# The last norm and the store of a two-block model in one stage, with the squares on two engines and one transfer for each tile

**Trace summary.** One profiled execution on the slowest core, in us unless ns is written; L12 is line 12 of the kernel. 1 busy time (PEld: TensorE's weight loads), 2 busy tenths in 40 slices (PEclk: granted clock), 3 DMA queues, 4 the chain that ended last, 5 costly groups with the idle time before them and its releaser, 6 DMA issues. The chain is left out here.

```text
span 3108.6 us, 32433 instructions
## 1 busy us (share of the span) xinstructions
PE 2678.0 (86%) x11370; PEld 1817.1 (58%) x11370; DVE 1900.2 (61%) x3882; ACT 1276.5 (41%) x2760; POOL 670.3 (22%) x638
## 2 busy tenths in 40 slices
PE   6997777898888877799999998898997786899997
PEld 6974657334444332255555554797784355678886
DVE  5767736767777677777777776555645554433323
ACT  2213423544444354555566554443243253222221
POOL 2320000443443443434443444000000100000000
PEclk9996788999999999999999999899996998999999
DMA  5950014999999999999999999454220001123321
GB/s 202 326 189 1 1 71 146 414 418 402 420 421 417 409 411 421 418 407 418 419 413 417 411 419 409 150 184 136 90 68 3 36 1 68 68 97 101 100 97 61
DMA packets 131107, 750.80 MB, mean 242 GB/s; under 512 B 17296, under 2 KB 17824, under 8 KB 64624
## 3 DMA queue, kind: packets, MB, share of 16 engines
q0 software_dynamic: 81824, 575.43, 45.5%
q1 hardware_dynamic: 49120, 173.30, 16.2%
HBM read 746.57 MB, written 2.10 MB: 241 GB/s over the span
## 5 line engine op out<-in xcount | busy, mean ns | idle before, releaser
L1568 PE MATMUL peer_y<-rows,diag 128*128 128x512 f32 x2048 | 997.7, 614 | 174.5 <-ACT diag L1548 163.2
L1522 DVE CUSTOM_DVE_ANT_0 rows<-rows,hidden 128x1024 f32<-128x1024 f32 x512 | 627.6, 1226 | 373.3 <-DMA rows<-in_peer_table,experts 369.8
L1509 POOL DMA_INDIRECT rows<-in_peer_table,experts x512 | 589.9, 1152 | 1035.5 <-PE peer_y L1568 790.8
L1568 PEld LDWEIGHTS peer_y<-rows,diag 128*128 128x128 f32 x2048 | 363.4, 192 | 590.1 <-ACT diag L1548 296.9
L1545 ACT ACTIVATE hid<-hid 128x1 f32<-128x1 f32 x512 | 102.7, 201 | 542.8 <-DVE hid L1522 536.4
L2022 DVE TENSOR_TENSOR piece_w_low<-piece_raw,piece_w_high 128x1024 fp32r<-128x1024 f32 x132 | 160.9, 1223 | 102.2 <-ACT piece_w_high L2017 102.2
L1548 ACT ACTIVATE diag<-ident,hid 128x128 f32<-128x128 f32 x512 | 205.6, 402 | 16.7
L2017 ACT ACTIVATE piece_w_high<-piece_raw 128x1024 fp32r<-128x1024 f32 x132 | 138.6, 1052 | 108.7 <-PE u_bank L151 77.6
L2144 DVE TENSOR_TENSOR silu<-silu,u_bank 128x256 f32<-128x256 f32 (+1 forms) x44 | 24.4, 555 | 227.8 <-PE u_bank L151 227.8
L1546 ACT ACTIVATE hid<-hid,gates 128x1 f32<-128x1 f32 x512 | 150.8, 295 | 16.6
L409 ACT ACTIVATE proj_w_high<-proj_raw 128x1024 fp32r<-128x1024 f32 (+2 forms) x57 | 57.7, 1014 | 229.3 <-PE proj_bank L151 229.3
(11 more groups left out here) (502 smaller groups left out, 5849.5 us busy)
## 6 DMA issues: line engine op xcount, KB each, us to landing
ada<-in_w_ada POOLq DMA_DIRECT2D x96, 384.0 KB, 5.0
piece_raw<-in_ffn_w_gate SPq DMA_DIRECT2D x44, 512.0 KB, 3.5
piece_raw<-in_ffn_w_up SPq DMA_DIRECT2D x44, 512.0 KB, 4.4
piece_raw<-in_ffn_w_down SPq DMA_DIRECT2D x44, 512.0 KB, 3.5
query_raw<-in_peer_w_query SPq DMA_DIRECT2D x32, 512.0 KB, 6.3
early_raw<-in_ffn_w_gate SPq DMA_DIRECT2D x22, 512.0 KB
early_raw<-in_ffn_w_up SPq DMA_DIRECT2D x22, 512.0 KB
early_raw<-in_ffn_w_down SPq DMA_DIRECT2D x22, 512.0 KB
```

The costliest lines, as they stand in the source:

```text
L1509: pool.indirect_dma_start(self.rows[:, b, :], None, self.table, bass.IndirectOffsetOnAxis(ap=self.experts[:, unit % self.SETS, n % TOPK:n ...
L1522: dve.tensor_tensor_reduce(out=self.rows[:, b, 0:D], in0=self.rows[:, b, 0:D], in1=self.hidden[:, tile, :], scale=1.0, scalar=0.0, op0=ALU ...
L1568: last = pe.matmul(self.y[self.bank(tile)][:, c * BANK:(c + 1) * BANK], self.diag[:, b, :], self.rows[:, b, D + c * BANK:D + (c + 1) * BAN ...
```

**Starting point.**

| what | value |
|---|---|
| time, median of 3 runs | 3113.13 us (3107.24 to 3114.97) |
| the profiled execution's own time | 3110.44 us |
| its span in the trace | 3108.6 us |
| PE (TensorE) busy | 2678.0 us (86%) |
| DVE (VectorE) busy | 1900.2 us (61%) |
| ACT (ScalarE) busy | 1276.5 us (41%) |
| POOL (GpSimd) busy | 670.3 us (22%) |
| DMA | 750.80 MB, mean 242 GB/s |
| last `x` addition of the feed-forward stage starts | 3088.80 us, takes 0.69 us |

**Computes.**

```python
def second_block(x, c, positions, ...):
    c_act = jax.nn.silu(c)
    for l in range(DEPTH):
        ...
        h = modulate(rmsnorm_2(x, norm_ffn2[l]), sh3, sc3)
        x = x + 0.5 * g3[:, None, :] * swiglu(h, ffn2_w_gate[l], ffn2_w_up[l], ffn2_w_down[l])
    return rmsnorm_2(x, norm_final)
```

**Modification.**

`norm_rows` and `store` are replaced by one function, `norm_and_store`. ScalarE squares tiles 0 and 2, VectorE tiles 1 and 3, into separate scratch rows. SyncE issues the weight load and then, each time VectorE has finished one tile's product, a transfer of that tile (512 KB); at the end it waits for all four. The root, the mean and the products are the operations of before.

```diff
--- before.py
+++ after.py
@@ -1187,47 +1187,6 @@
                      (scaled, 4), (turned, 4), (moved, KC), (out_done, 4)):
             s.used(n)
         beside.advance(END)
-
-
-def norm_rows(core, t, w_dram, src, dst):
-
-    nc = core.nc
-    with ExitStack() as ctx:
-        w = sbuf(nc, ctx, "rows_w", [P, D])
-        sq = sbuf(nc, ctx, "rows_sq", [P, D])
-        ss = sbuf(nc, ctx, "rows_ss", [P, TT])
-        w_in, squared, ms_ready, rstd_ready, done = [
-            Signal(core, f"rows_{n}") for n in ("w_in", "squared", "ms_ready", "rstd_ready", "done")]
-        block = ctx.enter_context(nc.Block(no_gpsimd_drain=True))
-
-        @block.sync
-        def _(sp):
-            sp.dma_start(w[:, :], w_dram.broadcast_to([P, D])).then_inc(w_in.handle, 16)
-
-        @block.scalar
-        def _(act):
-            for tile in range(TT):
-                if tile:
-                    act.wait_ge(squared.handle, squared.at(tile))
-                act.activation(sq[:, :], src[:, tile, :], ACT.Square, accum_out=ss[:, tile:tile + 1])\
-                   .then_inc(squared.handle, 1)
-            act.wait_ge(ms_ready.handle, ms_ready.at(1))
-            act.activation(ss[:, :], ss[:, :], ACT.Sqrt).then_inc(rstd_ready.handle, 1)
-
-        @block.vector
-        def _(dve):
-            chain = core.chain(dve, "dve_step")
-            dve.wait_ge(squared.handle, squared.at(TT))
-            chain.link(dve.tensor_scalar(ss[:, :], ss[:, :], 1.0 / D, EPS, ALU.mult, ALU.add))
-            dve.reciprocal(ss[:, :], ss[:, :]).then_inc(ms_ready.handle, 1)
-            dve.wait_ge(rstd_ready.handle, rstd_ready.at(1))
-            dve.wait_ge(w_in.handle, w_in.at(16))
-            for tile in range(TT):
-                dve.scalar_tensor_tensor(dst[:, tile, :], src[:, tile, :], ss[:, tile:tile + 1], w[:, :],
-                                         ALU.mult, ALU.mult).then_inc(done.handle, 1)
-
-        for s, n in ((w_in, 16), (squared, TT), (ms_ready, 1), (rstd_ready, 1), (done, TT)):
-            s.used(n)
 
 
 def peer_features(core, t, dram, half, feat, room, hidden, row_w, beside, weights, keys, keys_in):
@@ -2888,16 +2847,52 @@
     pass
 
 
-def store(core, t, out):
+def norm_and_store(core, t, w_dram, out):
+
     nc = core.nc
     with ExitStack() as ctx:
-        stored = core.sem("stored")
+        w = sbuf(nc, ctx, "rows_w", [P, D])
+        sq = sbuf(nc, ctx, "rows_sq", [P, 2, D])
+        ss = sbuf(nc, ctx, "rows_ss", [P, TT])
+        w_in, sq_act, sq_dve, ms_ready, rstd_ready, done, stored = [
+            core.sem(f"rows_{n}") for n in ("w_in", "sq_act", "sq_dve", "ms_ready", "rstd_ready", "done", "stored")]
+        rows = out.rearrange("o (t p) d -> p (o t) d", p=P)
         block = ctx.enter_context(nc.Block(no_gpsimd_drain=True))
 
         @block.sync
         def _(sp):
-            sp.dma_start(out.rearrange("o (t p) d -> p (o t) d", p=P), t.x[:, :, :]).then_inc(stored, 16)
-            sp.wait_ge(stored, 16)
+            sp.dma_start(w[:, :], w_dram.broadcast_to([P, D])).then_inc(w_in, 16)
+            for tile in range(TT):
+                sp.wait_ge(done, tile + 1)
+                sp.dma_start(rows[:, tile, :], t.x[:, tile, :]).then_inc(stored, 16)
+            sp.wait_ge(stored, 16 * TT)
+
+        @block.scalar
+        def _(act):
+            for n, tile in enumerate((0, 2)):
+                if n:
+                    act.wait_ge(sq_act, n)
+                act.activation(sq[:, 0, :], t.x[:, tile, :], ACT.Square, accum_out=ss[:, tile:tile + 1]).then_inc(sq_act, 1)
+            act.wait_ge(ms_ready, 1)
+            act.activation(ss[:, :], ss[:, :], ACT.Sqrt).then_inc(rstd_ready, 1)
+
+        @block.vector
+        def _(dve):
+            chain = core.chain(dve, "dve_step")
+            for n, tile in enumerate((1, 3)):
+                if n:
+                    dve.wait_ge(sq_dve, n)
+                dve.tensor_tensor_reduce(out=sq[:, 1, :], in0=t.x[:, tile, :], in1=t.x[:, tile, :], scale=1.0, scalar=0.0,
+                                         op0=ALU.mult, op1=ALU.add, accum_out=ss[:, tile:tile + 1]).then_inc(sq_dve, 1)
+            dve.wait_ge(sq_act, 2)
+            dve.wait_ge(sq_dve, 2)
+            chain.link(dve.tensor_scalar(ss[:, :], ss[:, :], 1.0 / D, EPS, ALU.mult, ALU.add))
+            dve.reciprocal(ss[:, :], ss[:, :]).then_inc(ms_ready, 1)
+            dve.wait_ge(rstd_ready, 1)
+            dve.wait_ge(w_in, 16)
+            for tile in range(TT):
+                dve.scalar_tensor_tensor(t.x[:, tile, :], t.x[:, tile, :], ss[:, tile:tile + 1], w[:, :],
+                                         ALU.mult, ALU.mult).then_inc(done, 1)
 
 
 def build(nc, dram, out):
@@ -2998,8 +2993,7 @@
         second_mixer(core, t, dram)
         swiglu(core, t, t.scale[:, 2, :], t.shift[:, 2, :], t.gate[:, 2, :], dram["ffn2_w_gate_2"],
                dram["ffn2_w_up_2"], dram["ffn2_w_down_2"][0])
-        norm_rows(core, t, dram["norm_final_2"], t.x, t.x)
-        store(core, t, out)
+        norm_and_store(core, t, dram["norm_final_2"], out)
 
 
 # ---- launch: one core; the host only lays data out, and adds constants of the shapes ----
```

**Outcome.** The kernel needs nearly the same time, 0.22% less.

| | before | after |
|---|---|---|
| time, median of 20 runs | 3111.57 us (3103.53 to 3117.87) | 3104.46 us (3098.11 to 3113.65) |
| ratio after / before | | 0.9978, 95% interval 0.997 to 0.9986 |
| span of the profiled execution | 3108.6 us | 3102.5 us |
| first square on ScalarE to the end of the span | 18.5 us | 12.2 us |

The ratio is 0.22% less time, 6.8 us of 3111.57, with an interval of 4.4 to 9.3 us (the medians themselves lie 7.1 us apart). The forecast gain of 5.7 us lies inside this interval and the forecast time of 3107.4 us 2.9 us above the median. The change of 0.22% is within 0.3%, and its interval, 0.14% to 0.30%, just reaches that.

What follows compares the result with a forecast made beforehand. The prediction took the last 19 us as a single chain without overlap; 2.4 us from the squares plus 3.3 us from the store gave 5.7 us off 3113.1, so 3107.4 us, range 3102.0 to 3112.0 us.

Steps and rivals of the forecast that it cites:

- The end is a pure chain: Last 19 us of the kernel: nothing overlaps, TensorE has finished, a single chain of squares, square root, products and store.
- The squares: Last stage: halving ScalarE's four squares, VectorE taking two and starting a little earlier, makes the products start 2.4 us earlier.
- The weight row: Load in the last stage: issued at 3089.83, landing 3.8 us later near 3093.6, just ahead of the products near 3094.0.
- The store: End of the kernel: splitting the 6.6 us store by tile leaves an estimated 3.3 us, a gain of 3.3 us.
- Only the last 512 KB are left after the products.: Split store: three tiles travel while VectorE multiplies the next ones, so only the last 512 KB remain after the products.
- The slower case: Final stores: four paying 3.8 us one after another from 3095.6, about 3116 us; chance 0.02 of over 0.3% slower.
- The size against the noise: Whole kernel: gain of 0.18%, less than the 7.7 us spread of runs before; chance 0.90 of staying within 0.3%.

**Why the prediction was right, and which terms were off.**

**The main cause.** The kernel became 6.8 us faster (interval 4.4 to 9.3) because its last stage, in which nothing overlaps, lost 6.3 us: 3.9 us because the store starts behind the first product and not behind the fourth, and 2.4 us because two engines share the squares. The traces show the two as distances, first product to the end 12.23 us before and 8.28 us after, first square to first product 6.24 us before and 3.88 us after. With the stage repeated 16 times the whole change took 3288.3 us and the stages of before 3375.4 us: 87 us (91.5 us when the traces are read from the first of these stages on), so the gain lies in this stage and not elsewhere in the program. Repeated in the same way, the split store alone gave 63.6 us and the shared squares alone 22.9 us, and 86.5 us is their sum.

**The end is a pure chain.** The prediction said that the last 19 us hold only this work, so that what leaves the chain leaves the time. That holds: everything ahead of the stage ended at 3089.70 in the trace after and at 3089.49 in the one before.

**The squares, forecast 2.4 us, measured 2.36 us.** Two squares on ScalarE take half of what four took, and VectorE's two, 1.23 us each, end 0.07 us before ScalarE is ready for its table load (3092.54 + 0.08 against 3092.69). VectorE could start 0.22 us before ScalarE, as was forecast. Before the root ScalarE loads its function table, which takes 1.28 us. The load starts as soon as ScalarE's own squares are done; it does not wait for the mean that the root will read, and this covers VectorE's work on the means (3092.74 to 3093.12) entirely.

**The weight row, forecast to stay just ahead.** It did, by 0.3 us: issued at 3090.04, it landed 3.9 us later, near 3093.94, and the products started at 3094.22, released by the root. The margin is due to the table load. When the stage was repeated 16 times, only the first one had a load, and in the other 15 the products waited for the row. There the gain of the squares alone fell from 2.36 us to about 1.6 us a stage: 0.4 us went to the wait for the row and 0.3 us to VectorE, which started its squares 0.07 us behind ScalarE there and ended them last. With a small Silu behind each root, so that every stage needed its load again, 14 of 16 stages waited for the root, and 31 more loads of 1.28 us made the 16 stages 2.8 us longer in the trace (195.6 against 192.8 us), less than 0.2 us for each stage. On the duration of one load the Trainium skill (ScalarE: Activation LUTs, What ACT_TABLE_LOAD costs) agrees, with about 1283 ns. It adds a drain of about 1380 ns, 2.66 us for a switch in all; in the single stage here the root starts 0.01 us behind the load's end and the load 0.02 us behind the last read of a sum, so for this place the measurement decides: a switch cost 1.3 us.

**The store, forecast 3.3 us, measured 3.95 us: this term was mis-sized.** The prediction took the gain as the 6.6 us of the whole store less an estimated 3.3 us for the last tile's 512 KB. Two figures in it were off. The estimate stood between a share of the bytes and the 3.8 us of the weight row, which is a load; the four stores landed 2.7 to 2.9 us after their issue, so the load was the wrong neighbour. And the store stage's own boundary was left out: the transfer was issued 0.34 us behind the last product with the boundary, and 0.03 us without it. Together that is 0.8 us; some 0.2 us of it went to a slightly longer way from the last landing to the end. What is left behind the last product went from 3108.6 - 3101.24 = 7.36 us to 3102.5 - 3099.09 = 3.41 us. Repeated 16 times with one stage but one transfer, the kernel took 3343.0 us, 55 us over the whole change and 9 us under the kernel that shares the squares but keeps two stages: overlap, not the boundary, is the large part. As a check on the size of a transfer, the fit in the Trainium skill (DMA: Bandwidth & Descriptors, Anatomy of one DMA), made for transfers that GpSimd issues, is 2.0 us and the bytes at 436 GB/s. That is an estimate of 6.8 us for 2048 KB and 3.2 us for 512 KB. SyncE's stores here took 6.6 and 2.8 us, so both came in 0.2 to 0.4 us below the fit.

**"Only the last 512 KB are left after the products."** This step did not hold as it was put. Three of the four transfers were issued before the last product ended, but 1.0 MB of the 2.1 MB still moved behind it (292 GB/s over 3.4 us). The store as a whole took the same time as before, 7.0 us from its first issue to the end (3095.53 to 3102.5, against 3101.58 to 3108.6), and ran at some 405 to 410 GB/s in both. VectorE makes 512 KB every 1.2 us, an estimate of 437 GB/s, so it is slightly ahead of the transfers. The gain is therefore better counted from the start of the store: its first issue came 5.21 us behind the start of the products before and 1.31 us behind it after, 3.90 us earlier, which is nearly all of the 3.95 us. That the forecast by the last tile came near is in part luck: it took the last transfer as a load that stands alone, while the transfer came at the end of a full stream.

**The slower case, transfers that pay their full time of 3.8 us one after another.** It did not come: VectorE finishes a tile every 1.2 us, each transfer is issued then, and each still lands 2.7 to 2.9 us after its issue, so two or three are on their way at once. Nothing was lost to the split, as the equal 7.0 us show.

**The size against the noise.** The gain was forecast at 0.18% and is 0.22%, with an interval of 0.14% to 0.30%; single runs of either kernel spread over 14 to 16 us. The measured median lies 2.9 us below the forecast time: the two terms explain 0.6 us of it, 1.6 us are due to the median of before itself, which was 3113.1 us over 3 runs and 3111.6 over 20, and the rest, some 0.8 us, is within the interval.

**What to carry to other kernels.**

At the end of a kernel, or wherever nothing overlaps, a store should leave tile by tile as the products come. What counts is how much earlier its first transfer starts, as long as the engine makes the tiles at least as fast as they are stored: here the store took 7.0 us either way, started 3.9 us earlier, and left 3.4 us behind the last product instead of 7.4. When a chain gets shorter, look for what was hidden beside it: a transfer issued at the start of the stage (here 3.9 us for the weight row) can become the next wait, and issuing it one stage earlier may take that limit away; that was not tried here. To judge a change of a few microseconds in a noisy kernel, repeat its stage many times and read the distances inside it from the trace, from the first repeated stage on: the work ahead took up to 9 us more in one profiled execution than in another (3089.4 to 3098.2 us), enough to hide the 2.8 us of the table loads. Check also that the repeated stage has the same waits as the single one.

**What the runs showed of the hardware that was not expected.**

- Square and Sqrt ran in turn without a table load between them: with the stage repeated 16 times there was one load, of 1.28 us, in the first stage and none in the other 15. With a Silu behind each root there were two loads in every stage.
- A table load is not held up by the wait of the operation it is for: it started at 3092.69, while the mean that the root waits for was ready only at 3093.12. 31 more loads of 1.28 us made 16 repeated stages 2.8 us longer; the rest of their 40 us lay under other engines' work.
- A load that spreads one row over 128 partitions (512 KB) landed 3.8 and 3.9 us after its issue in the single stages and 3.6 or 3.7 us in the median of the repeated ones, with single cases from 3.3 to 4.9 us. A store of 512 KB landed in 2.6 to 2.9 us on the same queue.
- Four stores of 512 KB, issued 1.2 us apart, took the same 7.0 us from the first issue to the end as one of 2048 KB; both moved some 405 to 410 GB/s.
